# Dilated attention's output products by halves of the heads, and one weight block split later

**Trace summary.** The page is one execution under the profiler, slowest core; times in us unless marked ns, Lnnn a source line. Parts: engine busy times, 40 slices in busy tenths (PEclk is TensorE's granted clock), DMA queues, the critical chain, the costliest instruction groups (busy, mean ns, idle before and its releaser), DMA issues.

```text
span 1485.7 us, 22996 instructions
## 1 busy us (share of the span) xinstructions
PE 1416.9 (95%) x8762; PEld 1249.3 (84%) x8762; DVE 1172.1 (79%) x1796; ACT 827.5 (56%) x1210; POOL 1.2 (0%) x5
## 2 busy tenths in 40 slices
PE   7989899999999999999999889999999999899997
PEld 6987788888998979999979768888878998788886
DVE  5898687897866656598669887799987966879997
ACT  2432444544443446444576435788866555678874
POOL 0000000000000000000000000000000000000000
PEclk8999999999999999999999999999999999999999
DMA  9982389997575514555735125799963544589992
GB/s 367 339 321 87 106 318 347 341 333 245 175 230 161 189 50 142 199 171 184 211 106 151 62 73 196 284 380 380 381 203 102 155 141 143 182 323 381 376 367 83
DMA packets 184480, 333.76 MB, mean 225 GB/s; under 512 B 13340, under 2 KB 127796, under 8 KB 184372
## 3 DMA queue, kind: packets, MB, share of 16 engines
q1 hardware_dynamic: 184372, 332.31, 64.8%
HBM read 331.18 MB, written 1.09 MB: 224 GB/s over the span
## 4 chain that ended last, share of the span: by engine, by line
PE 74%; DVE 13%; DMA 6%; ACT 3%; issue 3%; SPq 0%; DVEq 0%; ACTq 0%
PE PSA L641 13%; PE PSA L644 13%; PE PSA L646 13%; PE PSA L645 13%; PE PSB L644 5%; PE PSB L645 5%; PE PSB L646 5%; PE PSB L641 4%; DVE WL L1950 3%; DMA WR<-ffn_w_in 2%; DVE ACC L1947 2%; DVE T L1950 1%; DVE AR L1950 1%; DMA WR<-hyb_w_in 1%; ACT WH L1436 1%
## 5 line engine op out<-in xcount | busy, mean ns | idle before, releaser
L1950 DVE TENSOR_TENSOR WL<-WR,WH 128x1024 fp32r<-128x1024 f32 x352 | 422.1, 1218 | 101.6 <-ACT WH L1436 101.0
L1436 ACT CAST WH<-WR 128x1024 fp32r<-128x1024 f32 x352 | 356.8, 1048 | 116.0 <-DMA WR<-hyb_w_in 44.1
L644 PE MATMUL PSA<-XHL,WH 128*128 128x256 f32 x976 | 283.8, 291 | 8.5 <-ACT T L1425 2.2
L645 PE MATMUL PSA<-XHL,WH 128*128 128x256 f32 x976 | 277.9, 285 | 0.0
L646 PE MATMUL PSA<-XHL,WL 128*128 128x256 f32 x976 | 277.8, 285 | 0.0
L644 PEld LDWEIGHTS PSA<-XHL,WH 128*128 128x128 f32 x976 | 189.1, 194 | 14.0 <-issue 5.2
L645 PEld LDWEIGHTS PSA<-XHL,WH 128*128 128x128 f32 x976 | 189.2, 194 | 0.9 <-issue 0.5
L1950 DVE TENSOR_TENSOR WL<-AR,WH 128x1024 fp32r<-128x1024 f32 x152 | 178.3, 1218 | 14.1 <-ACT WH L1436 14.1
L646 PEld LDWEIGHTS PSA<-XHL,WL 128*128 128x128 f32 x976 | 189.0, 194 | 0.0
L644 PE MATMUL PSB<-WH,GH 128*128 128x512 f32 x416 | 165.8, 399 | 5.5 <-DVE GL L1950 5.5
L645 PE MATMUL PSB<-WL,GH 128*128 128x512 f32 x416 | 162.9, 392 | 0.0
(11 more groups left out here) (270 smaller groups left out, 2348.7 us busy)
## 6 DMA issues: line engine op xcount, KB each, us to landing
AR<-moe_w_gate_up SPq DMA_DIRECT2D x96, 512.0 KB, 6.1
WR<-ffn_w_in SPq DMA_DIRECT2D x88, 512.0 KB, 4.9
WR<-moe_w_gate_up SPq DMA_DIRECT2D x64, 512.0 KB, 5.9
AR<-ada_w SPq DMA_DIRECT2D x59, 512.0 KB, 9.2
AR<-moe_w_down SPq DMA_DIRECT2D x56, 512.0 KB, 6.3
WR<-ffn_w_out SPq DMA_DIRECT2D x44, 512.0 KB, 4.2
WR<-att_w_qkv SPq DMA_DIRECT2D x36, 512.0 KB, 5.4
AD<-ada_w SPq DMA_DIRECT2D x34, 512.0 KB, 6.5
```

Of the source, the lines that this page charges most:

```text
L644: e.matmul(o, lh, rh, start=start, stop=False, skip_group_check=True)
L645: e.matmul(o, lh, rl, start=False, stop=False, skip_group_check=True)
L1436: A(e.copy(hi_slot(m), raw_slot(m)), s_hi)
L1950: return e.tensor_tensor(o, i, j, op)
```

**Timings so far.**

| what | value |
|---|---|
| median of 3 runs | 1486.47 us (1483.64 to 1486.92) |
| the profiled execution's own time | 1487.45 us |
| its span in the profile | 1485.7 us |
| TensorE busy (matmuls) | 1416.9 us, 95% |
| VectorE busy | 1172.1 us, 79% |
| ScalarE busy | 827.5 us, 56% |
| mean granted TensorE clock | 0.984 |
| chain that ended last | TensorE 74%, VectorE 13%, DMA 6%, ScalarE 3%, issue 3% |

**Computes.**

```python
def dilated_attention_mixer(qkv, rel_bias):
    ...
    o_all = jnp.stack(outs)
    m_all = jnp.stack(maxes)
    l_all = jnp.stack(dens)
    w = l_all * jnp.exp(m_all - jnp.max(m_all, axis=0, keepdims=True))
    o = jnp.sum(w * o_all, axis=0) / jnp.sum(w, axis=0)
    return o.reshape(B, S, ATT_OUT).astype(qkv.dtype)

def sandwich(x, mod, g_pre, g_post, fn):
    shift, scale, gate = mod
    h = rms_norm(x, g_pre) * (1.0 + scale[:, None]) + shift[:, None]
    return x + gate[:, None] * rms_norm(fn(h), g_post)

# third stage: fn(h) = dilated_attention_mixer(h @ att_w_qkv[0], rel_bias) @ att_w_out[0]
```

**Patch.** The last phase of attention is made in two halves of four heads. The values of heads 0 to 3 go to PSUM bank 4, those of heads 4 to 7 to bank 5, for both query tiles. The first half is normalized, turned and split at units 11 to 13 of the loop (`normalize_heads(0)`, `turn_heads(0)`, `high_heads(0)`, `low_heads(0)`), and the weight blocks of the output are split inside the loop too. The output sums go to four banks of the ring (`adown`) instead of banks 4 to 7. `early_rows(m, x)` issues the 6 matmuls of row block x (0 or 1) for token tile m: (0, 0) ahead of the turning of the last unit, (0, 1) behind the last values, (1, 0) behind the turning of the second half, and (1, 1) between the two tiles of the last two row blocks. The filler products there go, and those of the third border write bank 4. VectorE splits the second weight block of the next stage in `pre`, behind both diagonals, and no longer in `post` ahead of tile 1.

```diff
--- before
+++ after
@@ -526,7 +526,7 @@
         aSb = [T1[:, 0:768], T1[:, 768:1536], T2[:, 0:768]]
-        aot = T1[:, 768:1792]
+        aot = GHF[:, 1024:2048]
@@ -618,6 +618,7 @@
         s_eol = sig("s_eout_low_made")
+        s_heads = sig("s_heads_turned")
@@ -651,14 +652,14 @@
-            def busy(count):
+            def busy(count, b=None):
...
                 prior = ring.prior[ring.i]
-                if prior:
+                if prior and b is None:
                     e.wait_ge(*prior)
                 for _ in range(count):
-                    mm(bank(ring.base + ring.i, 0, 256), ident, CT[:, 0:256], True, True)
+                    mm(bank(ring.base + ring.i if b is None else b, 0, 256), ident, CT[:, 0:256], True, True)
@@ -761,11 +762,13 @@
-            def down_by_tiles(rows, made, last, bank_of=lambda b: 4 + b, first=False):
+            def down_by_tiles(rows, made, last, bank_of=lambda b: 4 + b, first=False, between=None):
...
                     ts = slice(m * P, m * P + P)
+                    if m and between:
+                        between()
                     for x, i in enumerate(rows):
@@ -816,7 +819,7 @@
                     return
-                busy(13)
+                busy(13, 4 if n == 3 else None)
                 into_features_by_tiles(n, diag, [(s_diag.sem, 2 * n + m + 1) for m in range(2)], 0)
@@ -1050,7 +1053,8 @@
                     c = g * 512 + h * 64
-                    t = mm(bank(4 + qt, h * 64, h * 64 + 64), apts[i % 2][:, x * P:(x + 1) * P], avt[:, kt, c:c + 64],
+                    o = qt * 256 + h % 4 * 64
+                    t = mm(bank(4 + h // 4, o, o + 64), apts[i % 2][:, x * P:(x + 1) * P], avt[:, kt, c:c + 64],
                            x == 0, x == n - 1)
@@ -1060,21 +1064,56 @@
             wait_sums_read(STAGE["att"])
-            for i in range(18):
-                if i < 16:
-                    att_scores(i)
-                if i >= 15:
-                    busy(3 if i == 16 else 2)
+            def turn_heads(g):
+                if g:
+                    e.wait_ge(s_gl.sem, GLB["att"] + 1)
+                for m in range(2):
+                    e.wait_ge(s_ot.sem, 2 * g + m + 1 if g else 2)
+                    for f in range(2):
+                        at = m * 512 + (2 * g + f) * P
+                        t = e.transpose(bank(4, f * 256 + m * P, f * 256 + m * P + P), aot[:, at:at + P], ident)
+                t.then_inc(s_heads.sem, 1)
+            def att_sums(b):
+                return ring.uses["adown", b].b
+            early = []
+            def early_rows(m, x):
+                if not early:
+                    early.extend(piece() for _ in range(2))
+                    e.wait_ge(s_gl.sem, GLB["att"] + 1)
+                if x == 0:
+                    for b in (2 * m, 2 * m + 1):
+                        use(("adown", b), fill=(s_y.sem, 4 * STAGE["att"] + b + 1), free=(s_xn.sem, 8 + b + 1))
+                n, h, l = early[x]
+                for half in range(2):
+                    fs, ts = slice(half * 512, half * 512 + 512), slice(m * P, m * P + P)
+                    t = mm3(bank(att_sums(2 * m + half)), gh[:, x, ts], gl[:, x, ts], h[:, fs], l[:, fs], x == 0, False)
+                if m:
+                    t.then_inc(s_used.sem, 1)
+            for i in range(16):
+                att_scores(i)
                 if i >= 2:
...
                     att_project(*x)
-                if 1 <= i <= 16:
+                if i:
                     turn(i - 1, aSb[(i - 1) % 3], 3 * ((i - 1) % 2 + 1), (s_exp.sem, i))
-            busy(3)
-            turn_out("att", aot, 0)
-            busy(2)
-            down_by_tiles(range(4), [GLB["att"] + s // 2 + 1 for s in range(4)], True, first=True)
+                if i == 12:
+                    turn_heads(0)
+            early_rows(0, 0)
+            turn(15, aSb[0], 6, (s_exp.sem, 16))
+            att_value(14)
+            att_value(15)
+            early_rows(0, 1)
+            turn_heads(1)
+            early_rows(1, 0)
+            down_by_tiles(range(2, 4), [GLB["att"] + 2] * 2, True, att_sums, between=lambda: early_rows(1, 1))
             pre(3)
@@ -1171,7 +1210,7 @@
             busy(3)
-            turn_out("fox", fot, 2)
+            turn_out("fox", fot, 4)
             busy(4)
@@ -1459,7 +1498,7 @@
                         e.wait_ge(s_xn.sem, 4 * (n - 1) + b + 1)
-                    square(bank(4 + b) if n else quarter(junk, b), quarter(XT, b), st_pre[:, b:b + 1])
+                    square((quarter(junk, 1) if b == 3 else bank(5 + b)) if n == 3 else bank(4 + b) if n else quarter(junk, b), quarter(XT, b), st_pre[:, b:b + 1])
                 shift, sc = MC[:, n * 24:n * 24 + 8], MC[:, n * 24 + 8:n * 24 + 16]
@@ -1474,7 +1513,7 @@
                     e.wait_ge(s_y.sem, 4 * n + b + 1)
-                    square(quarter(junk, b), bank(4 + b), st_post[:, b:b + 1])
+                    square(quarter(junk, b), bank(ring.uses["adown", b].b if n == 2 else 4 + b), st_post[:, b:b + 1])
@@ -1613,6 +1652,10 @@
+            def high_heads(g):
+                e.wait_ge(s_heads.sem, g + 1)
+                A(e.copy(gh[:, 2 * g:2 * g + 2, :], v3(bank(4), 2)), s_gh)
             for g in range(3):
@@ -1628,7 +1671,10 @@
                     keep_turned(i - 1, 3 * ((i - 1) % 2 + 1), apts[(i - 1) % 2], i - 2)
-            high_out("att")
+                if i == 12:
+                    high_heads(0)
+                    hi_to(ends[2] - 1)
+            high_heads(1)
             post(2, "att")
@@ -2084,15 +2130,18 @@
                     V(ts(diag[:, m, :], ident, y, -1.0, ALU.mult, ALU.mult), s_diag)
+                lo_to(ends[n - 1] + 1)
                 split_features(n)
...
                 for m in range(2):
-                    lo_to(ends[n] + m)
+                    if m == 0 or n != 2:
+                        lo_to(ends[n] + m)
                     for b in (2 * m, 2 * m + 1):
                         e.wait_ge(s_sq.sem, 8 * n + 4 + b + 1)
-                        V(stt(quarter(T1, b), bank(4 + b), -1.0, quarter(RS, b % 2), ALU.mult, ALU.mult))
+                        ps = bank(ring.uses["adown", b].b if n == 2 else 4 + b)
+                        V(stt(quarter(T1, b), ps, -1.0, quarter(RS, b % 2), ALU.mult, ALU.mult))
                     y = negated_root(st_post, m, 8 * n + 6 + 2 * m)
@@ -2362,6 +2411,20 @@
+            def normalize_heads(g):
+                for qt in range(2):
+                    at = slice(8 * qt + 4 * g, 8 * qt + 4 * g + 4)
+                    e.wait_ge(s_exp.sem, 8 * g + 7 + qt)
+                    V(e.reciprocal(rd[:, at], den[:, at]))
+                    e.wait_ge(s_val.sem, 8 * g + 8)
+                    V.wait()
+                    V(tt(v3(aot[:, qt * 512 + g * 256:qt * 512 + g * 256 + 256], 4), v3(bank(4 + g, qt * 256, qt * 256 + 256), 4),
+                         wide(rd[:, at], 64), ALU.mult), s_ot)
+            def low_heads(g):
+                low_of(GLB["att"] + g + 1, 2 * g, 2 * g + 2, v3(bank(4), 2))
             def low_out(stage):
@@ -2397,8 +2460,14 @@
                         key_or_value(kind, x, g)
-            normalize_out(aot, 16)
-            low_out("att")
+                if i == 11:
+                    normalize_heads(0)
+                if i == 13:
+                    low_heads(0)
+                if i == 14:
+                    lo_to(ends[2] - 1)
+            normalize_heads(1)
+            low_heads(1)
             post(2, "att")
```

**Estimate beforehand.** Attention's end was taken as bound by a chain across engines, with TensorE partly issuing fillers. A gain of 5.5 us at tile 1's scaling, less 0.5 us in the loop, gave net 5.0 us: 1481.5 us, range 1479.3 to 1484.3.

**Effect.** The kernel needs nearly the same time, 0.34% less.

| | before | after |
|---|---|---|
| median | 1486.99 us (22 runs) | 1482.80 us (22 runs) |
| ratio after/before, 95% interval | | 0.9966 (0.9955 to 0.9977) |
| span of the profiled execution | 1485.7 us | 1480.1 us |
| mean granted TensorE clock | 0.984 | 0.982 |
| unit 10's bias addition to the next stage's first product | 56.15 us | 51.40 us |

The kernel became faster by 0.34%, about 5.1 us of 1487. The two medians alone differ by 4.2 us, 0.28%, which lies within the interval too.

A forecast was written before the change was run, and what follows sets the result against it.

The forecast's parts named there:

- a gain of 5.5 us at the border: At attention's end, the scaling of token tile 1 starts near 551.5 instead of 557.07: 5.5 us gained.
- The first product of the second half moves from 545.85 to 544.4: First output product on the second half of the heads, after its normalizations, turn, cast and low part: near 544.4.
- turn, copy and values could follow at once on the last exponential: Behind the exponential ending near 537.5, turn and copy take about 0.8 us each; last values start near 539.3, not 540.72.
- Behind the second half, tile 0 needs 12 products instead of 24, and tile 1's first sum is done 18 products after tile 0's instead of 24: Output products: tile 0's first sum complete near 546.5, ScalarE's square near 546.7, tile 1's first sum near 550.7.
- VectorE takes 4.8 us on tile 0 and is then free for tile 1: From ScalarE's square to the end of tile 0's update: 4.8 us, so VectorE is free near 551.5.
- VectorE's split of a weight block of the next stage costs nothing behind both diagonals: The block, begun at 555.71 before, moves behind both diagonals, where VectorE idles for ScalarE anyway.
- The added work in the loop costs 0.5 us: Added half normalizations, cast and weight blocks inside the attention loop delay its last units by 0.5 us.
- All is passed on to the next stage: The 5.5 us gained at tile 1's scaling passes on whole, since the next stage is bound by TensorE.
- The way from there to the second half's first product: Last values, 539.3 to 540.9, then normalizations 1.1, turn 0.8, cast 0.55, low part 0.7 and hand-overs, to 544.4.

**Why the prediction was right in its mechanism and size, and which step missed.**

The prediction said 5.0 us faster, 1481.5 us, from a gain of 5.5 us at the border less 0.5 us in the loop. The measured ratio of 0.9966 is 5.1 us, and the stretch from VectorE's bias addition of attention's unit 10 to the next stage's first product fell by 4.75 us, from 56.15 to 51.40. That 5.1 lies so near 5.0 says little, since its interval is 3.4 to 6.7 us; the stretch is the closer measure.

The main cause is the one that was argued: 18 of the 48 output matmuls run while the second half of the heads is still being valued, normalized, turned and split. With halves kept but fillers of the same length in place of those 18, the stretch was 54.98 us: the early matmuls are worth 3.58 us of the 4.75. With only twelve early it was 52.78 us, so six more are worth 1.38 us, 0.23 each. The other 1.17 us came from the rest: halves instead of whole tiles behind the last values, and the new order and count of fillers. No run separates those. The traces place the gain of the kernel with fillers: its last value products start 0.47 us earlier than before, as the last unit is now turned ahead of unit 14's values and not behind them, and its first output product another 0.84 us.

Point by point:

- *The first product of the second half moves from 545.85 to 544.4.* The forecast was too early. Put on the time of the trace before (the changed kernel's trace runs 0.95 us later already at unit 10, so this is taken off) it came at 545.17, and with the early products running it gained only 0.68 us instead of 1.45. The step that missed is that turn, copy and values could follow at once on the last exponential: the last values were put at 539.3 and started at 540.24. The last exponential itself was 0.43 us late, within the 0.5 us that had been set aside for the loop. Behind it ScalarE first copies the turned unit 14 (0.46 us), and only then has the last turn its place: TensorE waited 0.27 us for that copy, and the turn began 0.51 us after the exponential's end. This copy had been left out. It set the turn's start and not the early products ahead of it: with fillers in their place the turn began as late (27.19 us behind unit 10's bias addition, 27.18 with the products).
- *Behind the second half, tile 0 needs 12 products instead of 24, and tile 1's first sum is done 18 products after tile 0's instead of 24.* Right: ScalarE's first squares of the two tiles started 2.34 us behind the second half's first product and 4.08 us after that (2.3 and about 4.0 said).
- *VectorE takes 4.8 us on tile 0 and is then free for tile 1.* Right: 4.80 us, from the square's start at 548.46 to the scaling of tile 1 at 553.26. With the block gone from there the scaling of tile 1 followed with no idle time.
- *VectorE's split of a weight block of the next stage costs nothing behind both diagonals, the scaling matrices of that stage.* Right: with it there VectorE still waited 0.51 us for ScalarE. What the block was worth had not been priced by itself. Put back in the changed kernel it cost 1.02 us; moved in the kernel before, where VectorE had to wait for tile 1's sum anyway, it gave 0.02 us.
- *The added work in the loop costs 0.5 us.* Right in size: exponential of unit 15 0.43 us late. The castings, splits and half normalizations fell mostly into time in which ScalarE and VectorE had idled (VectorE's waits in these units had been 0.7 to 2.2 us before): VectorE alone got 3.1 us of added work there, and the last bias addition came 0.43 us late.
- *All is passed on to the next stage.* It was within the stretch: the last output product came 4.76 us earlier and the next stage's first product 4.75. The whole time agrees as far as it can show it: 5.1 us by the ratio, 3.4 to 6.7 by its interval.

So one step missed: the last copy made the last values 0.44 us later than said, once the loop's 0.5 us is counted. The way from there to the second half's first product took 4.93 us where 5.1 were said, which gave 0.17 us back; the remaining 0.27 us is about what the measured 4.75 us lacks to 5.0.

The prediction spoke of the fillers only as of places that products can take, and did not price them. They do work of their own: with the twelve fillers left out and nothing else changed, the kernel before was slower by 0.22% (0.03 to 0.40) and its stretch 3.71 us longer, and TensorE's granted clock there fell from 1.00 to 0.50. In the changed kernel real products stand in their places, and its clock stayed at 1.00 from 516 to 576 us. No run left these places empty in the changed kernel.

**What to carry to other kernels.**

Where a stage ends in a chain across engines and fillers keep TensorE's clock up, look for output products that need only the part of the data that is ready: in this kernel six of them took their own issue time off the end (1.38 us), and all eighteen together 3.58 of their 4.12 us. Price a side job, such as a weight split, at the place where the engine has work ready behind it; the same move can be worth nothing before another change and most of its length behind it (0.02 and 1.02 us here, for a block of 1.22 us). Size a filler by its time and not its count: two fillers too many in each of three places made the stretch 2.02 us longer.

**What the runs showed of the hardware.**

- The clock fell behind a gap of 1.64 us. In the kernel before without its twelve fillers TensorE was busy for 2.36 of the 4 us from 536 to 540, with this gap in them, and the granted clock was 0.54 in the next 4 us and 0.50 for 8 us more, though TensorE was busy 3.1 to 3.7 of each 4 us. It came back at about 554, under output products back to back. The price of leaving out twelve fillers was 3.71 us. The Trainium skill, "TensorE: Matmul & The Clock Gate", Part 1, puts it as "the default state is throttled, and activity releases the throttle". The traces agree: 1.2 GHz without the fillers' activity and 2.4 GHz with it.
- The stretch of 56 us was the same within 0.02 us in one trace each of two kernels that differ only in where VectorE splits one weight block (56.15 and 56.13), while the unchanged 915 us behind it differed by up to 4.4 us between traces. For changes of this size a stretch between two fixed marks tells more than a dozen whole times did here.
